# Mixed rounds of four chunks instead of two, with the look-up of three gathered tiles moved into them

**Profile.** How to read it: one execution, slowest core, us unless ns; L and a number is a source line. 1 busy time by engine, 2 the same in 40 slices (tenths; PEclk the granted TensorE clock), 3 DMA queues, 4 the chain that set the end, 5 groups by cost and what they waited for, 6 DMA issues and landing times.

```text
span 3595.2 us, 46717 instructions
## 1 busy us (share of the span) xinstructions
PE 3023.8 (84%) x15278; PEld 2401.6 (67%) x15310; DVE 3207.7 (89%) x5783; ACT 961.0 (27%) x1599; POOL 1795.7 (50%) x1627
## 2 busy tenths in 40 slices
PE   8899994778991014778799999999999999999995
PEld 5454442554581013566699988889999888889884
DVE  4369889997999998787799999999999999999998
ACT  1310011661010004787222222222222222222220
POOL 0015776324477404887555555454555555555550
PEclk9799997999995557999899999999999999999997
DMA  8118999537899201566999899899988989999983
GB/s 270 41 51 288 395 400 356 163 117 284 293 404 402 119 0 29 115 139 156 332 318 320 315 323 325 320 317 323 321 312 320 319 305 335 332 325 317 321 318 129
DMA packets 448540, 950.03 MB, mean 264 GB/s; under 512 B 193552, under 2 KB 220304, under 8 KB 448400
## 3 DMA queue, kind: packets, MB, share of 16 engines
q0 software_dynamic: 184320, 671.17, 51.1%
q1 hardware_dynamic: 264080, 277.32, 24.3%
HBM read 899.09 MB, written 49.28 MB: 264 GB/s over the span
## 4 chain that ended last, share of the span: by engine, by line
PE 29%; DVE 16%; issue 7%; DMA 2%; POOL 1%; ACT 1%; DVEq 0%; SPq 0%; POOLq 0%; another core or an unknown queue 0%; ACTq 0%
PE twin L1218 14%; PE twin L1235 14%; DVE xln L1717 3%; DVE wbuf L1638 3%; DVE peer_sb L1649 2%; DVE xln L1649 2%; DVE gate_sb L1672 1%; POOL big L603 1%; DVE al_sb L1676 1%; DVE ul_sb L1445 1%; ACT uh_sb L633 1%; PE twin L1190 1%; DMA spread_gates<-wbuf 1%; DMA spread_gates<-big 1%; DMA wbuf<-in_pu,idx_sb 1%
## 5 line engine op out<-in xcount | busy, mean ns | idle before, releaser
L620 POOL DMA_INDIRECT wbuf<-in_pu,idx_sb x288 | 357.9, 1243 | 332.3 <-DVE gate_sb L1638 246.5
L620 POOL DMA_INDIRECT wbuf<-in_pv,idx_sb x288 | 345.8, 1201 | 331.4 <-DVE xln L1649 144.1
L1218 PE MATMUL twin<-xh_sb,uh_sb 128*128 128x320 f32 x2048 | 468.0, 310 | 25.2 <-DVE ul_sb L1445 25.2
L1218 PE MATMUL twin<-xh_sb,ul_sb 128*128 128x320 f32 x2048 | 468.1, 310 | 0.0
L1218 PE MATMUL twin<-xl_sb,uh_sb 128*128 128x320 f32 x2048 | 468.0, 310 | 0.0
L1235 PE MATMUL twin<-vh_sb,ah_sb 128*128 128x512 f32 x1280 | 406.0, 399 | 27.3 <-DVE xln L1717 21.6
L1717 DVE TENSOR_TENSOR xln<-xln,twin 128x1024 f32<-128x1024 f32 x320 | 389.1, 1216 | 28.1 <-PE twin L1235 26.1
L1235 PE MATMUL twin<-vl_sb,ah_sb 128*128 128x512 f32 x1280 | 397.4, 392 | 0.0
L1235 PE MATMUL twin<-vh_sb,al_sb 128*128 128x512 f32 x1280 | 396.1, 391 | 0.0
L1218 PEld LDWEIGHTS twin<-xh_sb,uh_sb 128*128 128x128 f32 x2048 | 346.5, 189 | 30.5 <-issue 23.4
L603 POOL TENSOR_SCALAR big<-small,big 128x128 f32<-128x128 f32 x288 | 257.5, 905 | 211.9 <-ACT big L633 183.1
(11 more groups left out here) (230 smaller groups left out, 6005.8 us busy)
## 6 DMA issues: line engine op xcount, KB each, us to landing
wbuf<-in_ut SPq DMA_DIRECT2D x128, 512.0 KB, 7.2
wbuf<-in_pv SPq DMA_DIRECT2D x128, 512.0 KB, 5.8
spread_gates<-wbuf SPq DMA_DIRECT2D x5, 4096.0 KB, 21.1
spread_gates<-big SPq DMA_DIRECT2D x5, 4096.0 KB, 20.8
gate_sb<-spread_gates SPq DMA_DIRECT2D x64, 320.0 KB, 5.9
big<-spread_gates SPq DMA_DIRECT2D x64, 320.0 KB, 6.8
wbuf<-in_dft_sample SPq DMA_DIRECT2D x4, 2048.0 KB, 19.8
xln<-in_x SPq DMA_DIRECT2D x10, 512.0 KB, 7.4
```

Source lines behind the costliest of these rows:

```text
L620: pool.indirect_dma_start(ring[n % RING], None, (pu, pv)[v], bass.IndirectOffsetOnAxis(ap=idx[:, NG_P + g, c:c + 1], axis=0))\
L1218: last = nc.tensor.matmul(act_psum[e][:, h, 0:HN], lhs[:, e, k, :], rhs[:, k, h * HN:(h + 1) * HN], start=(k == 0 and rhs is xh and lhs is ...
```

**Starting point.**

| what | before |
|---|---|
| median of three runs | 3606.09 us (3598.53 to 3612.29) |
| profiled execution, its time and span | 3597.03 us, 3595.2 us |
| busy in the span | TensorE 3023.8, VectorE 3207.7, ScalarE 961.0, GpSimd 1795.7 us |
| 1200 to 1300 us | TensorE 13.08, VectorE 92.64 us busy; granted TensorE clock 0.50 |
| 1300 to 1400 us | TensorE 16.43, VectorE 90.06 us busy; granted TensorE clock 0.50 |
| 2200 to 2500 us (mixed rounds) | TensorE 294.75, VectorE 290.21 us busy; granted clock 1.00; DMA share 0.90 |
| TensorE's idle from 1700 us on | 25.2 us for low parts of U, 21.6 us for additions, 4.9 us for low parts of V |

**Computes.**

```python
def chunk(xc):                                     # 128 tokens
    q = (xc @ wq).reshape(TOKEN_BLOCK, PEER_HEADS, 2, PEER_HALF)
    sc = jnp.einsum('thcd,hcnd->thcn', q, subkeys)
    s_top, i_top = lax.top_k(sc, PEER_TOPK)        # 16 of 128 keys, for two halves
    cand = s_top[:, :, 0, :, None] + s_top[:, :, 1, None, :]
    cidx = i_top[:, :, 0, :, None] * PEER_N_KEYS + i_top[:, :, 1, None, :]
    best, pos = lax.top_k(cand.reshape(...), PEER_TOPK)
    eidx = jnp.take_along_axis(cidx.reshape(...), pos, axis=-1)
    g = jax.nn.softmax(best, axis=-1)
    act = jax.nn.gelu(jnp.einsum('td,thkd->thk', xc, u[eidx]))
    return jnp.einsum('thk,thkd->td', g * act, v[eidx])

x = layer_norm(DEEPNORM_ALPHA * x + peer(x, ...), ln2_g, ln2_b)
```

**Modification.** A round takes four chunks (32 rounds instead of 64). The sums over its four chunks stay in PSUM, five accumulators in four double banks (the first and the fifth share one, the third and fourth lie where the activations do), so that five additions come to a round of four chunks. The gated activations `ah`, `al` have one buffer instead of two, U three slots for one chunk each, V one buffer of four chunks; raw U and V land where the low part is written later. TensorE takes the activations and then the sums of the same round, and no longer runs a round ahead. The scores of the three gathered sample tiles are kept in DRAM (`held`) and read back into an area that is free in the mixed rounds; their retrieval, 35 pieces for each tile, is dealt out over rounds 0 to 21 between the slots. While two of the three tiles are worked off the ring of gathered rows has five buffers, then eight. The prompt tiles get their last normalisation and go out ahead of the gate loop.

```diff
-NP = NK // 2
-HALF_AT = [(2 * h * NP // (2 * NG_S) + 1) // 2 for h in range(2 * NG_S + 1)]
+ROUND = 4
+NR = NK // ROUND
+U_SLOTS = 3
+NH = 3
+HELD = range(NG - NH, NG)
+HALF_AT = [0, 6, 12, 17, 22, 27, 32]
+PIECES, GATES_A, GATES_B = 35, 25, 34
+PIECES_AT = [27, 8] + [0] * 5 + [7] * 5 + [0, 5] + [4] * 7 + [2]
+HELD_AT = [0, 6, 12]
+RING_1 = 5
+PHASE_2 = (NH - 1) * 2 * NSLOT
-DVE_ORDER = "1 v0 1 v1 * g0 1 l0 1 u0 g1 a u1 1 a l1 1 a 1 a 1 a"
+DVE_ORDER = ("p 1 1 1 1 1 1 g0 1 l0 1 1 1 u3 g1 v0 l1 1 1 v1 g2 v2 l2 v3 u4 1 1 g3 1 l3 1 u5 1 1 u6 1 1 "
+             "a0 a1 1 1 a2 1 1 1 a3 *")
...
+        acc = [twin[2], twin[3], twin[0], twin[1], twin[2]]
...
-            def sums(q, par):
-
-                pe.wait_ge(ah_done, q * 2 + 2)
-                pe.wait_ge(al_done, q * 2 + 4)
-                pe.wait_ge(vh_done, q * 2 + 2)
-                pe.wait_ge(vl_done, q * 2 + 4)
-                for t in range(ND):
-                    pe.wait_ge(y_add, q * ND + t + (ND - 1))
...
+            def sums(q):
...
+                pe.wait_ge(y_add, q * ND + ND)
+                for t in range(2):
+                    for e in range(ROUND - 1):
+                        if t == 0:
+                            ready(e)
+                        part(t, e)
+                ready(ROUND - 1)
+                for t in range(2):
+                    part(t, ROUND - 1).then_inc(y_mm, 1)
+                for t in range(2, ND):
+                    if t < 4:
+                        pe.wait_ge(hid_done, q * ROUND + (t + 3))
+                    else:
+                        pe.wait_ge(y_add, q * ND + (ND + 1))
+                    for e in range(ROUND):
+                        last = part(t, e)
                     last.then_inc(y_mm, 1)
-            for e in range(2):
-                activations(0, e)
-            with pe.Fori(0, NP // 2 - 1) as i:
-                for par in range(2):
-                    for e in range(2):
-                        activations(i * 2 + (par + 1), e)
-                    sums(i * 2 + par, par)
...
+            def peer_round(q, j):
+                for e in range(ROUND):
+                    activations(q, j, e)
+                sums(q)
...
-            for t in range(NT_P, NG):
-                for piece in retrieval(t, True, t < NT_P):
+            for t in range(NT_P):
+                ln_stats(t)
+            ln_apply(4, 0, NT_P, y_done, 2, 32, gains_p)
+            for t in range(NT_P, NG - NH):
+                for piece in retrieval(turn_of(t), pre, t, 5):
                     piece()
                 restart()
...
+            looks = []
+            for k, t in enumerate(HELD):
+                looks += retrieval(NT - NH + k, look, t, 6)
...
+                todo = items_of(q)
+                for what in DVE_ORDER.split():
+                    if what == "p":
+                        if q:
+                            add(q - 1, ND - 1)
```

**Outcome.** New time over old: 0.9853, so faster.

The changed kernel takes 3552.18 us in the median of four runs (3545.19 to 3554.21), the kernel before 3602.31 us beside it (3598.06 to 3612.29). The ratio is 0.9853, with a 95% interval of 0.9827 to 0.988: about 50 us faster, where 127 us had been forecast from 3602 (3475 us), and 12 us above the top of the range.

What follows compares the result with a forecast made beforehand. VectorE was taken to bound the front, and VectorE and TensorE to be both near full in the mixed rounds; 3606 - 150 + 20 = 3476, forecast 3475 us, 3415 to 3540 us in 8 of 10 cases.

Steps and rivals of the forecast that it cites:

- 20 us in the rounds: Mixed rounds: 45 us of added costs less about 25 us that the engines leave to gain, so +20 us over the rounds.
- Three retrievals of 50 us leave the front: Before the gate matrices, where VectorE is the bound: only the dense tile's retrieval stays, so about 150 us fall out.
- the prompt tiles' normalisation: Final normalisation of two prompt tiles, some 10 us, moves from the tail to the front; counted as nought.
- TensorE needs 54.8 us for four chunks: Mixed rounds: 96 activation and 60 sum pairs take 54.8 us against 55.6 us now, so TensorE's floor is within 2%.
- VectorE loses 195 us of additions in the rounds: Over 32 new rounds VectorE loses 195 us, takes in 150 us of retrieval; its load ends 1.4 us a round lower.
- Coupling, ring and full rounds: Mixed rounds: single-buffered activations and shared PSUM, five rows instead of eight, and 29-item rounds cost 1.4 us each, 45 us.
- The way to the other side: TensorE waits 5 us at each of 32 round turns for VectorE; with 20 us for the ring, about 3636 us; slower 0.05.

**Why the prediction was right in its sign and wrong in its size.**

The main cause of the measured outcome is that much of what the three retrievals (the look-ups of expert numbers) gave in front was given back in the rounds. The work area they need there leaves five buffers for gathered rows instead of eight, and their pieces take time of VectorE and push the slots together in the rounds that hold them (a slot is one pass of VectorE over one gathered row, 1.22 us). VectorE waits 137.5 us for rows where it had waited 7.3 us. In the ten rounds 12 to 21 it is busy or waiting for rows in 612 of 616 us, so it sets the pace, and TensorE waits.

With the rounds of four alone (retrieval in front, eight buffers) the rounds took 1787.0 us; in the changed kernel they took 1894.4 us, 107 us more. A run with the same slots and the same ring, but with nothing done in the retrievals' places, took 1856.5 us: 69 of the 107 us are the supply of rows, 38 us the pieces' own time. Of the 69 us some 40 came with five buffers and evenly placed slots, the rest with the slots pushed together.

The forecast had the kernel 130 us faster, 150 us from the front less 20 us in the rounds. The two traces lie 52 us apart. Of the 78 us between, 35 us are missing in the front and 43 us in the rounds. Point by point:

- **Three retrievals of 50 us leave the front, 150 us.** Right in kind, but the rounds begin 115 us earlier, not 150. From the last prompt sum to the first dense tile 192.3 us became 58.8 us, 133.5 us less, with 9.1 us for the prompt tiles' normalisation in it. The forecast had counted that normalisation as nought, because the tail would lose it, but the tail did not shrink (36.5 and 37.2 us): VectorE works off the statistics of seven tiles there and begins the last addition 10.3 us after TensorE's last sum. Another 18.5 us went ahead of the rounds: the prompt tiles' sums ended 9.8 us later, the gate loop took 2.3 us more, and the way from it into the rounds 35.0 instead of 28.6 us, where the last gate store now stands on its queue behind the held scores (the retrievals' input, kept in DRAM) and four V loads. Why the prompt sums end later is open: in the four traces with held scores they end at 1208.5 to 1213.6 us, in the three with the retrieval in front at 1200.4 to 1205.5 us.
- **TensorE needs 54.8 us for four chunks, within 2% of the present pace.** The need was right: 55.4 us wherever it waits for nothing. The present pace was not. It had been counted from 54 additions in 300 us, 55.6 us for four chunks; by TensorE's own matmuls ten rounds of that stretch took 285.3 us (2206.84 to 2492.1 us), 57.1 us for four chunks, and all 64 old rounds 57.2 us (1831.8 / 32). So there were 59 us to gain in the rounds, not 25, and the rounds of four alone gained 45 us (1831.8 to 1787.0). This was luck: it hid 34 us of the miss.
- **VectorE loses 195 us of additions in the rounds and takes in 150 us of retrieval.** Right: its busy time over the whole run fell by 180 us, and in rounds 12 to 21, which hold the 35 pieces of one retrieval, it had 42 us more to do than with the same slots and empty pieces. What was not weighed is that this ate the slack: with eight buffers and no pieces VectorE had 51 us to spare in those ten rounds, with five buffers and the pieces it had 4 us (552 us busy and 60 us of waits for rows in 616 us).
- **Coupling, ring and full rounds at 1.4 us a round, 45 us.** This is the step that failed, by its size. The three were named and given one small price together. Above 55.4 us a round the changed kernel lost 122 us. The coupling (one buffer for the activations, sums that share PSUM) was 14 us of it: without the other two, rounds ran at 55.8 us. The ring of five and the full rounds were the other 107 us. Five buffers kept to the end, with nothing else changed, cost 32 us for the third tile alone, and with no retrieval in the rounds five instead of eight cost 68 us. The landing time of a row stood in the trace of before, 6.3 us in the median from 2200 to 2500 us; five slots last 6.1 us, so by this estimate five buffers are too few wherever many slots follow one another, and this was not looked at.
- **The burst.** Not foreseen: four V loads go out at once, which follows from rounds of four, and a row asked for beside them lands after 8.6 to 9.4 us instead of 5.7 to 6.7 us, just when six slots stand in a row. Spreading two of the loads gave 19 us.
- **The way to the other side, TensorE waiting 5 us at each round's turn, 3636 us.** The waits came, up to 8.7 us, but seldom at the turn (1.9 us at most there) and not in every round: they stand at the fourth chunk, in rounds up to 22, for the low part of U that VectorE makes. Making that part earlier did not help: 3611.67 us, since VectorE then waits 106.8 us for the U that has not come.

The Trainium skill, page "Perfetto Trace Analysis", section "Optimization Strategy", says that the same gap repeating on the engine that should be full can mean too few buffers. TensorE's gap at the fourth chunk agrees with it: it comes 18 times in rounds 0 to 22 of the changed kernel (72 us), never with eight buffers and no retrieval in the rounds, and 7 times in rounds 23 to 31 when five buffers are kept to the end (17 us).

**What to carry to other kernels.**

Work moved off a bare stretch into a full one costs its room as well as its time: ask which buffers it takes, and set their number against the landing time of what they hold (here five slots of 1.2 us each against 6 to 9 us). Where two engines are both within a few per cent of full, such terms add up, and none may be priced alone. Loads that a larger round lets go at one moment can delay the other transfers of that moment, as the gathered rows were delayed here, so put such rows in the sum.

**What the runs showed of the hardware.**

The landing time of one gathered transfer (128 rows, one for each token of a tile) went with the loads beside it: in one round of the changed kernel 5.7 to 6.7 us in the later part, 8.6 to 9.4 us beside four loads of 512 KB, and 7.9 to 8.5 us with two of the four moved. Eight buffers did not make it shorter (9.5 us in the median in the first 10 us of a round); they kept VectorE from waiting for it (22.1 us in all rounds, 137.5 us in the changed kernel). Over rounds 12 to 21 the DMA share was highest (0.93, 335 GB/s) in the kernel that waited least for rows (9.5 us, retrieval in front and eight buffers), and lowest (0.87, 309 GB/s) in the changed kernel (60 us). So a busy share near 0.9 did not tell which kernel was short of rows; the waits did.

In the changed kernel TensorE's granted clock was 0.57 in the 4 us after a wait of 3.56 us and 1.00 in the 20 us behind them; over rounds 12 to 21 it was 0.97, against 1.00 in the kernel without such waits.
